# Writing out periods 1 to 4 of TensorE's expert loop in a weight-streaming MoE kernel

### What does this kernel compute?

```python
logits = xt @ w_r + b_r
top_v, top_i = lax.top_k(logits, TOP_K)
gw = jax.nn.softmax(top_v, axis=-1)
combine = jnp.sum(jax.nn.one_hot(top_i, N_EXPERTS) * gw[..., None], axis=1)
for e in range(N_EXPERTS):
    hdn = xt @ w1[e] + b1[e]
    gate = jnp.minimum(hdn[:, :D_FF_EXPERT], SWIGLU_LIMIT)
    up = jnp.clip(hdn[:, D_FF_EXPERT:], -SWIGLU_LIMIT, SWIGLU_LIMIT)
    act = (up + 1.0) * gate * jax.nn.sigmoid(SWIGLU_ALPHA * gate)
    out = out + combine[:, e:e + 1] * (act @ w2[e] + b2[e])
```

### What was edited?

TensorE's first loop (periods 1 and 2) becomes a Python loop, so that its two passes are written out with constant counts. Periods 3 and 4 are written out in the same way, and the last loop begins at period 5 (`BLOCKS[0]` is 6), with one pass for these inputs. The matmuls, their order, the waits and the other engines' programs stay; TensorE's program grows by fifteen steps of instructions: 17 steps of code for 32 steps of work become 32.

```diff
             pe.wait_ge(steps_ready, 1)
             blocks = pe.value_load(n_steps[0:1, 1:2], min_val=BLOCKS[0], max_val=BLOCKS[-1])
             n = blocks * PERIOD + LAST
-            with pe.Fori(1, EMBED_BLOCK) as period:
+            for period in range(1, EMBED_BLOCK):
                 for r in range(PERIOD):
                     step(period, r)
             pe.wait_ge(wpickT_ready, EMBED_BLOCK * PERIOD + 1)
...
             for b in range(KD):
                 embed(b)
             pe.wait_ge(pw_ready, KD)
-            with pe.Fori(EMBED_BLOCK, blocks) as period:
+            for period in range(EMBED_BLOCK, BLOCKS[0] - 1):
+                for r in range(PERIOD):
+                    step(period, r)
+            with pe.Fori(BLOCKS[0] - 1, blocks) as period:
                 for r in range(PERIOD):
                     step(period, r)
             for r in range(LAST):
```

### What did one profiled run look like?

One profiled execution on the slowest core, in us unless ns is written; L12 is line 12 of the kernel. 1 busy time (PEld: TensorE's weight loads), 2 busy tenths in 40 slices (PEclk: granted clock), 3 DMA queues, 4 the chain that ended last, 5 costly groups with the idle time before them and its releaser, 6 DMA issues.

```text
span 1083.6 us, 14554 instructions
## 1 busy us (share of the span) xinstructions
PE 1059.2 (98%) x5924; PEld 501.3 (46%) x5924; DVE 273.1 (25%) x756; ACT 171.6 (16%) x305; POOL 18.2 (2%) x26
## 2 busy tenths in 40 slices
PE   9999999999999999999999999999999999999997
PEld 8884454444444444444444444444433434334366
DVE  7563721111111111111101111111111111111143
ACT  2550510000111111100011111111110111001034
POOL 0100200000000000000000000000000000000001
PEclk9999999999999999999999999999999999999998
DMA  9957689999999999999999999999999999999941
GB/s 284 352 221 293 272 328 426 432 417 434 425 430 429 431 430 435 428 432 431 432 426 432 428 428 428 430 431 433 434 431 429 429 431 433 429 425 428 427 188 40
DMA packets 34063, 425.89 MB, mean 393 GB/s; under 512 B 5366, under 2 KB 8654, under 8 KB 16236
## 3 DMA queue, kind: packets, MB, share of 16 engines
q1 hardware_dynamic: 34028, 425.37, 93.6%
HBM read 423.53 MB, written 1.43 MB: 392 GB/s over the span
## 4 chain that ended last, share of the span: by engine, by line
PE 77%; DMA 22%; DVE 0%; ACT 0%; SPq 0%; issue 0%; ACTq 0%
PE bank L1663 29%; DMA ring<-in_w 21%; PE bank L1700 17%; PE bank L1324 5%; PE bank L1578 5%; PE bank L1552 3%; PE bank L1774 3%; PE bank L1412 3%; PE bank L1600 2%; PE bank L1680 2%; PE bank L1563 2%; PE bank L1687 1%; DMA w_in<-in_w_in 1%; PE bank L1648 1%; PE bank L1505 1%; PE bank L1555 1%
## 5 line engine op out<-in xcount | busy, mean ns | idle before, releaser
L1663 PE MATMUL bank<-ring,xgT 128*64 128x512 f32 x2048 | 447.2, 593 | 13.0 <-DMA ring<-in_w 13.0
L1663 PEld LDWEIGHTS bank<-ring,xgT 128*64 128x64 f32 x2048 | 146.9, 137 | 295.1 <-issue 267.2
L1700 PE MATMUL bank<-ring,actT 128*64 128x512 f32 x1024 | 233.6, 598 | 0.4 <-ACT actT L720 0.4
L1700 PEld LDWEIGHTS bank<-ring,actT 128*64 128x64 f32 x1024 | 68.0, 136 | 115.0 <-issue 110.6
L1178 DVE TENSOR_SCALAR gmin<-bank 128x512 f32<-128x512 f32 x32 | 22.1, 692 | 337.1 <-PE bank L1663 337.1
L718 ACT ACTIVATE sig<-gmin 128x512 f32<-128x512 f32 x32 | 20.1, 629 | 433.1 <-DVE gmin L1178 433.1
L1110 DVE TENSOR_TENSOR xgT<-bank,vecT 128x512 f32<-128x512 f32 x32 | 22.1, 692 | 208.7 <-PE bank L1563 208.0
L1578 PE MATMUL bank<-wpickT,y 64*128 64x256 f32 x528 | 66.2, 389 | 0.5 <-ACT y L734 0.5
L1172 DVE TENSOR_SCALAR wpick<-slot_no,pos,share 128x128 f32<-128x128 f32 (+1 forms) x96 | 27.1, 338 | 146.6 <-PE bank L1663 146.6
L1578 PEld LDWEIGHTS bank<-wpickT,y 64*128 64x128 f32 x528 | 48.2, 186 | 31.0 <-issue 25.1
L731 ACT ACTIVATE y<-bank 128x512 f32<-128x512 f32 x31 | 18.5, 597 | 227.3 <-PE bank L1700 227.3
(11 more groups left out here) (307 smaller groups left out, 643.3 us busy)
## 6 DMA issues: line engine op xcount, KB each, us to landing
ring<-in_w SPq DMA_DIRECT2D x53, 4096.0 KB, 33.5
ring<-in_w SPq DMA_DIRECT2D x86, 2048.0 KB, 30.8
w_in<-in_w_in SPq DMA_DIRECT2D x3, 2048.0 KB, 12.3
w_out<-in_w_out SPq DMA_DIRECT2D x1, 4096.0 KB, 15.5
w_pg<-in_w_pg SPq DMA_DIRECT2D x4, 1024.0 KB, 27.1
h<-in_x_prompt SPq DMA_DIRECT2D x2, 512.0 KB, 3.9
w_in<-in_w_in SPq DMA_DIRECT2D x2, 512.0 KB, 7.4
w_in<-in_w_in SPq DMA_DIRECT2D x1, 1024.0 KB, 10.4
```

The source lines that it names most:

```text
L1663: ins = pe.matmul(bank[part][r, :], xgT[:, (k % FOUR) * W1_QUADS + k // FOUR, :], w[:, c:c + HALF], start=False, stop=(k == W1_SLOTS - 1), ...
L1700: ins = pe.matmul(bank[2][CAP * m:CAP * (m + 1), :], actT[:, half:half + CAP], pair[:, c:c + HALF], start=(f == 0), stop=(f == FF // P - 1 ...
```

### How long did it take before?

| what | before |
|---|---|
| time, median of 3 | 1085.19 us (1084.48 to 1085.42) |
| profiled execution: time / span | 1085.3 us / 1083.6 us |
| TensorE matmul busy | 1059.2 us (98%) |
| VectorE, ScalarE, GpSimd busy | 273.1, 171.6, 18.2 us |
| chain that ended last | PE 77%, DMA 22% |
| read from HBM | 423.53 MB, 392 GB/s over the span |
| instruction queues q8 and q14 | 28 and 7 packets, 0.46 and 0.06 MB |
| granted TensorE clock, mean | 0.997 |

### What happened to the run time?

Change in run time: +0.29%.

| what | before | after |
|---|---|---|
| time, median of 8 runs each | 1085.91 us | 1088.55 us (1088.07 to 1091.51) |
| ratio | | 1.0029 (95% interval 1.0019 to 1.0039) |
| profiled execution: time / span | 1085.3 / 1083.6 us | 1088.4 / 1086.7 us |
| TensorE's code packets (q8) | 28, 0.46 MB | 47, 0.77 MB |

A forecast was written before the change was run, and what follows sets the result against it. The prediction took the weights' stream, with DMA engines full, to bound the kernel where the change acts. It summed 0 us saved and 1.3 us added for code fetches to 1086.5 us, range 1084.3 to 1089.8 us.

The forecast's parts named there:

- the weights' stream bounds this part: First loop, both passes: DMA engines full (share 1.00 and 1.01, 428 and 431 GB/s), so TensorE's early savings hardly count.
- loop jumps and register counts cost TensorE nothing: TensorE's steps: written out or last in a loop pass, each takes 27.57 us, so loop and counts are worth 0 us.
- some 20 more packets on a saturated stream: Periods 2, 4 and 5 now fetch code: some 21 packets, 0.33 MB, all on the saturated weights' stream.
- The other way that it weighed: Jumps back and loop entries hold up refills, straight code keeps the stream fuller: 1082.5 us; faster by over 0.2%: 0.08.
- the likeliest case: Whole kernel: time within 0.2% of before, chance 0.57; slower by over 0.2% had 0.35.
- bytes over the whole stream: Added code fetches on the weights' stream: 0.33 MB / 430 GB/s = 0.8 us.
- time over 16 engines: Added code fetches by DMA occupancy: 0.3% of 137.8 us, three times, 1.2 us.
- a term of 1.3 us: Code fetches of the three newly fetching passes, all on the path: 1.3 us added.
- The third way: Added code fetches by the rate lost: 3/431 of 137.8 us, three times, 2.9 us, called rough because of rounding.
- the case of one engine taking every packet: Worst slow side: every transfer waits for that engine, 21 times 0.94 us, about 1105 us; no chance of its own.
- The rival of TensorE's clock: Rival in the experiments, not the prediction: TensorE's clock costs the time, 1.7 us per fall within expert steps; no chance given.

### Why the time rose, and why the forecast was too small

**The main cause.** The written-out periods made TensorE fetch 19 more packets of code (47 instead of 28, 16 KB each) while the weights' stream already filled the DMA engines. Each packet delays one DMA engine, each weight transfer is split over 16, and TensorE waits for the last of the 16 shares, whose landings the trace records one by one. Half of the shares took all the delay: the first share of the last `w1` piece landed at 1020.24 us (1020.12 before), the last at 1028.44 us (1025.34 before). These 3.1 us are the 3.1 us between the profiled executions. The lag follows the packets: in the kernel before, the lags of the eight late shares sum to 19.4 us at 411 us and still at 557 us, with no packet between, and to 27.7 us at 689 us, after six packets; in the kernel after, where the packets go on, they climb through all of this stretch, to 60.4 us in the end. The median of the runs rose from 1085.91 to 1088.55 us, ratio 1.0029 (1.0019 to 1.0039).

The Trainium skill, page "DMA: Bandwidth & Descriptors", section "Why a DMA increments its semaphore by 16 and not by 1", says that the engines of a DMA finish independently and that only the full 16 means landed data; the trace agrees, with shares up to 8.2 us apart.

**That fetched code by itself slows the stream is shown**, apart from TensorE's code. With 10,000 straight instructions on the idle GpSimd, and TensorE's program as it was, the kernel took 1131.33 us; with 8,000 instructions of the same kind run from a loop on GpSimd, which added one packet instead of 78, it took 1085.26 us, ratio 1.0002. GpSimd's packets fall on one share and not on eight, so this shows the way and not the price of TensorE's.

**What was right.** The forecast said that the weights' stream bounds this part, that loop jumps and register counts cost TensorE nothing, and that the only effect is some 20 more packets on a saturated stream. A step took 27.57 us in either form, and 19 packets came. The other way that it weighed, straight code that keeps the stream fuller (1082.5 us), did not show: period 2 ran at 430 instead of 431 GB/s. The direction held: the sum was 1086.5 us, and the measured 1088.55 us lies in the range of 1084.3 to 1089.8 us. But the likeliest case was given as a change within 0.2%, and it was 0.29%. Of the 2.05 us between sum and result, 0.7 us is the kernel before itself: the forecast started from 1085.19 us, the median of three runs, and the median of eight is 1085.91 us.

The Trainium skill, page "Runtime: NRT & Kernel Launch", section "Instruction fetch mechanics", says that a sequencer fetches its program in 16 KiB blocks through a DMA queue of its own and that the cost of crossing a block is "mostly hidden". The trace agrees on TensorE's blocks (0.46 MB in 28 packets), and it is hidden from TensorE, whose steps stay at 27.57 us; it isn't hidden from a saturated weights' stream, which lost 3.1 us to 19 blocks. The same section of the Trainium skill prefers full unrolling to branches; here the measurement speaks against it, as the loop's jump back cost 0 us and its second pass fetched 0 packets.

**The step that was mis-sized** is a packet's cost. It was taken as bytes over the whole stream (0.8 us) and as time over 16 engines (1.2 us), for a term of 1.3 us; it measured 2.6 us by the medians and 3.1 us in the profiles. Both ways average over 16 engines, while a transfer waits for the slowest. Only eight shares carry the load, and a packet costs more than its own record: the eight late shares' lags sum to 60.3 us after and 30.6 us before (first half of the last `w2`), so 29.7 / 19 = 1.6 us for each packet, where its record shows a median of 1.07 us. The third way, by a loss of 3 GB/s in each pass, gave 2.9 us, near by accident: the second pass lost 1 GB/s (431 to 430), since the other engines ran on.

The forecast also set aside the case of one engine taking every packet, with 1105 us, because "the earlier fetches show no such lag". They did show a lag, 5.2 us in the kernel before, but in the spread of the shares' landings and not in the mean GB/s, where it was sought. The case itself is what GpSimd's packets do: 78 of 8 KB, all behind one share, 45.3 us.

**The rival of TensorE's clock.** After two waits of 2.43 and 2.41 us the profile after shows a fall to the lower level, 1.2 instead of 2.4 GHz, for 3.4 us each, seen in the stages of 730 to 745 and 910 to 925 us (clock 0.89), and 32 matmuls then take 8.78 instead of 7.09 us. That is 3.4 us in all, near the loss, but not its cause in this profile. The weights at the first fall were 2.1 us late (733.95 instead of 731.84 us) before it began, at 734.05 us. From 690 us on no transfer's first share landed over 0.2 us later than before, ahead of the falls or behind them, so the falls held up no refill. And a later wait for weights (1.94 us) takes up what the falls delayed. Of the eight runs, the two with a mean clock of 0.998, above the 0.997 of the kernel before, took 1088.07 and 1088.52 us; the other six, at 0.993 to 0.995, took 1088.07 to 1091.51 us, so in some of them the falls may add a little. The falls come behind longer waits, but not behind each: with only periods 3 and 4 written out one came after a wait of 1.92 us and none after one of 2.64 us. Why, the runs don't show.

```profile
730.00:745.00 15.00, 12.57 (x68) 5.04 (x64) 2.70 (x4) 0.63 (x1) 0.00 (x0) 0.89 1.01 431
...
910.00:925.00 15.00, 14.26 (x85) 6.71 (x85) 3.06 (x6) 1.63 (x3) 0.00 (x0) 0.89 1.03 443
```

**How it scales.** With only periods 1 and 2 written out there were 6 more packets, and the ratio was 1.0012 (1.0002 to 1.0022); with only periods 3 and 4 there were 13 more and it was 1.0030 (1.0018 to 1.0041). The spread of the shares grows with the packets, 5.2, 6.3, 7.4 and 8.2 us for 0, 6, 13 and 19 more. The times are too rough to show a line, and that of periods 3 and 4 is longer than its packets explain. Fewer packets than before (22, with one loop for periods 1 to 5) brought no gain, 1085.83 us; there the embedding had to move, and the stream ran dry for a while (367 instead of 423 GB/s from 305 to 320 us).

### What carries over to other kernels?

Where a stream fills the DMA engines and sets the end, straight code is traffic: count the instruction packets in the saturated stretch, and price them by the slowest engine, not by their bytes. A loop whose later passes fetch nothing, as here, costs nothing there, and an idle engine's long straight code can cost far more than TensorE's (45.3 us for 0.64 MB against 3.1 us for 0.31 MB). Read a stream's health from the spread of a transfer's shares (5.2 and 8.2 us here); the mean GB/s (431 and 430) hides an engine that lags.

### What was not expected of the hardware?

- TensorE's code packets (16 KB on q8) delay eight of the 16 shares, GpSimd's (8 KB on q14) one: 1.6 us of lag and 0.58 us of time for each packet, against records of 1.07 and 0.31 us. Which engines these are, and why a packet costs more than its record, the traces don't say.
- A loop of five steps fetched 7 packets in its first pass and none in its second.
- A lag stays: with no packet fetched, the eight lags of the kernel before summed to 19.4 us at 411 us and at 557 us; they shrank where the stream ran dry (11.0 to 5.1 us with one loop for periods 1 to 5).
- A loop of 50 compiled waits on GpSimd took 4.69 us for each pass.
